# Feed-forward of a decoder layer: up and down blocks interleaved, or in two stages with the products kept in device memory

**Trace summary.** How to read it: one execution, slowest core, us unless ns; L and a number is a source line. 1 busy time by engine, 2 the same in 40 slices (tenths; PEclk the granted TensorE clock), 3 DMA queues, 4 the chain that set the end, 5 groups by cost and what they waited for, 6 DMA issues and landing times.

```text
span 1120.3 us, 18131 instructions
## 1 busy us (share of the span) xinstructions
PE 1099.9 (98%) x6998; PEld 1069.7 (95%) x6998; DVE 792.3 (71%) x1517; ACT 337.1 (30%) x548; POOL 21.3 (2%) x31
## 2 busy tenths in 40 slices
PE   7999999999999999999999999999999999999995
PEld 7999988888999999999999999999999999999994
DVE  6963788998978866657666667665667667576777
ACT  7443445576447211111111111111111111111244
POOL 0100000000000000000000000000000000000004
PEclk9999999999999999999999999999999999999998
DMA  7310210125342111111111111111111111111104
GB/s 250 111 33 30 94 39 20 38 76 209 133 150 77 39 57 39 51 43 56 37 39 55 56 37 37 56 40 54 37 56 37 56 37 41 53 52 43 38 16 152
DMA packets 25323, 72.18 MB, mean 64 GB/s; under 512 B 3488, under 2 KB 10016, under 8 KB 25248
## 3 DMA queue, kind: packets, MB, share of 16 engines
q1 hardware_dynamic: 25136, 71.45, 18.6%
q10 hardware_dynamic: 144, 0.15, 0.1%
HBM read 66.76 MB, written 5.87 MB: 65 GB/s over the span
## 4 chain that ended last, share of the span: by engine, by line
PE 93%; DVE 3%; ACT 1%; DMA 1%; issue 1%; SPq 0%; DVEq 0%
PE psum L1549 72%; PE psum L1756 8%; PE psum L1586 2%; PE psum L1615 2%; PE psum L1616 2%; PE psum L1617 2%; PE psum L1652 1%; PE psum L1702 1%; PE psum L1692 1%; DMA x_sb<-in_x 1%; PE psum L1640 1%; PE psum L1602 1%; DVE zb L1442 0%; DVE h_lo L887 0%; ACT h_hi L577 0%
## 5 line engine op out<-in xcount | busy, mean ns | idle before, releaser
L1549 PE MATMUL psum<-h_hi,w_hi 128*128 128x344 f32 x1176 | 379.1, 322 | 0.0
L1549 PE MATMUL psum<-h_lo,w_hi 128*128 128x344 f32 x1176 | 376.1, 320 | 0.0
L1549 PE MATMUL psum<-h_hi,w_lo 128*128 128x344 f32 x1176 | 376.1, 320 | 0.0
L553 ACT ACTIVATE w_hi<-raw 128x1024 fp32r<-128x1024 f32 x88 | 93.1, 1058 | 443.1 <-PE psum L1549 421.3
L1549 PEld LDWEIGHTS psum<-h_hi,w_hi 128*128 128x128 f32 x1176 | 221.1, 188 | 1.2 <-POOL w_lo L503 0.3
L1549 PEld LDWEIGHTS psum<-h_lo,w_hi 128*128 128x128 f32 x1176 | 221.0, 188 | 0.9
L1549 PEld LDWEIGHTS psum<-h_hi,w_lo 128*128 128x128 f32 x1176 | 221.3, 188 | 0.0
L1358 DVE TENSOR_TENSOR x_sb<-psum,x_sb 128x344 f32<-128x344 f32 x240 | 121.7, 515 | 78.7 <-PE psum L1549 78.6
L1549 PE MATMUL psum<-act_hi,w_lo 128*128 128x344 f32 x480 | 154.4, 322 | 0.0
L1549 PE MATMUL psum<-act_hi,w_hi 128*128 128x344 f32 x480 | 154.0, 321 | 0.0
L1549 PE MATMUL psum<-act_lo,w_hi 128*128 128x344 f32 x480 | 153.7, 320 | 0.0
(11 more groups left out here) (241 smaller groups left out, 1566.7 us busy)
## 6 DMA issues: line engine op xcount, KB each, us to landing
raw<-in_w SPq DMA_DIRECT2D x105, 512.0 KB, 3.2
x_sb<-in_x SPq DMA_DIRECT2D x8, 516.0 KB, 4.9
out_y<-x_sb SPq DMA_DIRECT2D x12, 344.0 KB, 2.5
x_sb<-in_x SPq DMA_DIRECT2D x2, 1376.0 KB, 11.2
x_sb<-in_x SPq DMA_DIRECT2D x4, 344.0 KB, 5.4
raw<-in_w SPq DMA_DIRECT2D x2, 256.0 KB, 4.3
zb<-in_ck SPq DMA_DIRECT2D x1, 512.0 KB, 3.6
zb<-in_cv SPq DMA_DIRECT2D x1, 512.0 KB, 4.5
```

The lines of the kernel that those rows point to most:

```text
L553: nc.scalar.activation(split_hi[split_of(s)][:, :], raw[s % RAW][:, :], ACT.Copy).then_inc(w_hi_ready, 1)
L1549: ins = mm(out, a, b, start=(at == 0), stop=(at == n - 1))
```

**Timings so far.**

| | kernel before |
|---|---|
| time, median of 3 | 1122.42 us |
| span of the profiled execution | 1120.3 us |
| TensorE matmul busy | 1099.9 us (98%), 6998 matmuls |
| VectorE busy | 792.3 us (71%) |
| ScalarE busy | 337.1 us (30%) |
| DMA | 72.18 MB, mean 64 GB/s |
| chain that ended last | PE 93%, DVE 3%, ACT 1%, DMA 1% |
| longest wait of TensorE | 7.2 us, for the first inputs |

**Reference program.**

```python
up = rmsnorm(x, g_ffn) @ w_up                            # (T, 1024) @ (1024, 2 * 2816)
upc, ffn_buf_new = causal_conv(ffn_buf, up, ffn_conv_w)  # depthwise, 3 taps along the tokens
u, gt = jnp.split(upc, 2, axis=-1)
x = x + (jax.nn.silu(gt) * u) @ w_down                   # (T, 2816) @ (2816, 1024)
...
y = rmsnorm(x, g_final)
```

**Patch.** All 44 up slots now come first. The product of each of the first 20 blocks is stored to a new tensor `act_d` in device memory. Then 30 down pairs follow, ten for each token tile: a pair loads its two products for that tile (344 KB) and two down slots of weights, so the down weights of these ten block pairs are loaded three times. The ten pairs of a tile accumulate in eight PSUM banks and are evacuated once. The eleventh pair comes last, as before. The hardware loops are gone: all instructions are written out.

```diff
@@ TensorE @@
-            with pe.Fori(0, LOOPS) as i:
-                up_slot(LOOP_JOB0, LOOP_SLOT0, i)
-                pe.wait_ge(act_split, i * 2 + 2)
-                down_slot(0, LOOP_SLOT0 + 1, i)
-                up_slot(LOOP_JOB0 + 3, LOOP_SLOT0 + 2, i)
-                down_slot(1, LOOP_SLOT0 + 3, i)
-                up_slot(LOOP_JOB0 + 6, LOOP_SLOT0 + 4, i)
-                up_slot(LOOP_JOB0 + 9, LOOP_SLOT0 + 5, i)
+            for c in range(2, 2 * NF):
+                up_slot(FFN_JOB0 + NT * c, FFN_SLOT0 + c)
+            for i in range(DOWNS):
+                down_pair(i)
+            def down_pair(i):
+                t, g = divmod(i, DOWN_PAIRS)
+                e = ENTRIES[i % len(ENTRIES)]
+                pe.wait_ge(act_split, i + 1)
+                for m in range(KD):
+                    s = DOWN_SLOT0 + 2 * i + m // 4
+                    if m % 4 == 0:
+                        w_lo_wait(s)
+                    if g == 0 and t:
+                        pe.wait_ge(down_read, KD * (t - 1) + m + 1)
+                    elif g == 0:
+                        pe.wait_ge(job_read, UP_JOBS_END - 3 + max(m - 4, 0))
+                    for kk in range(2):
+                        wh, wl = wslot(s, kk * 4 + m % 4)
+                        xh, xl = h_hi[:, e + kk, tile(0)], h_lo[:, e + kk, tile(0)]
+                        for p, (a, b) in enumerate(((wh, xh), (wh, xl), (wl, xh))):
+                            ins = mm(down_ps[m], a, b, start=(g == kk == p == 0), stop=(g == DOWN_PAIRS - 1 and kk == 1 and p == 2))
...
@@ SyncE @@
+            def store_act(n):
+                sp.wait_ge(act_ready, n + 1)
+                sp.dma_start(act_d[n], act_f[n % 2]).then_inc(act_stored[n % 2], 16)
+            def load_act(i):
+                t, g = divmod(i, DOWN_PAIRS)
+                for c in range(2):
+                    sp.wait_ge(act_stored[c], 16 * (g + 1))
+                if i >= 2:
+                    sp.wait_ge(act_split, i - 1)
+                sp.dma_start(stage[i % 2], act_d[2 * g:2 * g + 2, :, t * TW:(t + 1) * TW].rearrange("c p t -> p c t")).then_inc(act_landed[i % 2], 16)
+            for s in range(FFN_SLOT0 + RAW, N_SLOTS):
+                q = s - DOWN_SLOT0
+                if 0 <= q < 2 * DOWNS and q % 2 == 0:
+                    load_act(q // 2)
+                load_slot(s)
+                n = (s - FFN_SLOT0 - 6) // 2
+                if s % 2 == 0 and 0 <= n < STORED:
+                    store_act(n)
@@ ScalarE @@
+            def split_act(i):
+                e = ENTRIES[i % len(ENTRIES)]
+                act.wait_ge(act_landed[i % 2], 16 * (i // 2 + 1))
+                if i < len(ENTRIES):
+                    act.wait_ge(job_done, UP_JOBS_END - 2)
+                else:
+                    act.wait_ge(half_done, 2 * (i - len(ENTRIES)) + 2)
+                nc.scalar.activation(h_hi[:, e:e + 2, tile(0)], stage[i % 2], ACT.Copy).then_inc(act_hi_ready, 1)
...
@@ VectorE @@
+            for n in range(NF):
+                if n:
+                    if n > 1:
+                        carry_in(2 * n, pad_g)
+                    for t in range(n == 1, NT):
+                        ffn_evac(n, 0, t, pad_g)
+                gate_half(n)
+                if n:
+                    w_lo_ffn(FFN_SLOT0 + 2 * n + 2)
+                    carry_in(2 * n + 1, pad_u)
+                    for t in range(NT):
+                        ffn_evac(n, 1, t, pad_u)
+                else:
+                    dve.wait_ge(conv_g_ready, 1)
+                up_half(n)
+                if n:
+                    w_lo_ffn(FFN_SLOT0 + 2 * n + 3)
+            for i in range(DOWNS):
+                act_rest(i)
+                if i:
+                    w_lo_ffn(DOWN_SLOT0 + 2 * i)
+                    w_lo_ffn(DOWN_SLOT0 + 2 * i + 1)
+                if i == 1:
+                    last_rest(0)
+                    last_rest(1)
+                if i and i % DOWN_PAIRS == 0:
+                    for m in range(KD):
+                        down_evac(KD * (i // DOWN_PAIRS - 1) + m)
```

More of the change, by code:

```diff
@@ L55 @@
 FFN_SLOT0 = OUT_SLOT0 + NT * KD
[L56 to L59, removed]
+DOWN_PAIRS = NG - 1
+DOWNS = NT * DOWN_PAIRS
+DOWN_SLOT0 = FFN_SLOT0 + 2 * NF
+LAST_SLOT0 = DOWN_SLOT0 + 2 * DOWNS
 N_SLOTS = LAST_SLOT0 + 2
+DOWN_BANK = (3, 4, 5, 6, 7, 0, 1, 2)
+ENTRIES = (0, 2, 6)
+STORED = 2 * DOWN_PAIRS
 K_SLOT, LX_SLOTS, LG_SLOTS, V_SLOT, Q_SLOT0, SC_SLOTS, SU_SLOTS, SB_SLOT0 = 0, (1, 3), (2, 4), 5, 6, (10, 12), (11, 13), 14
@@ L68 @@
 FFN_JOB0 = OUT_JOB0 + NT * KD
[L69 to L70 removed]
+UP_JOBS_END = FFN_JOB0 + 6 * NF
 UNITS = NB * G
@@ L86 @@
 FIN_ADDED = [(t, m) for t, g in FIN_GROUPS for m in g[1:]]
-assert T % NT == 0 and TW % 2 == 0 and TW >= 256 and (PER_SLOT % RAW, PER_SLOT % SPLIT) == (0, 0)
+assert T % NT == 0 and TW % 2 == 0 and TW >= 256 and DOWN_SLOT0 % 4 == FFN_SLOT0 % 4 == 0
 def pe_tasks():
@@ L158, in split_of @@
         return (s - OUT_SLOT0) % 4
-    if s == FFN_SLOT0 + 2:
-        return 2
+    if s >= FFN_SLOT0:
+        return s % 4
     return s % SPLIT
@@ L166, in split_before, with block_of @@
     return max((r for r in range(s) if split_of(r) == split_of(s)), default=None)
+def block_of(s):
+    if s < OUT_SLOT0:
+        return Z_BLOCK[s]
+    if s < FFN_SLOT0:
+        return Z_SLOTS + (s - OUT_SLOT0) % KD
+    base = Z_SLOTS + KD
+    if s < DOWN_SLOT0:
+        g, c = divmod(s - FFN_SLOT0, 4)
+        return base + c if g == 0 else base + 4 + 6 * (g - 1) + (0, 1, 4, 5)[c]
+    q = s - DOWN_SLOT0
+    g, h = (q // 2 % DOWN_PAIRS, q % 2) if s < LAST_SLOT0 else (DOWN_PAIRS, s - LAST_SLOT0)
+    return base + 4 + 6 * g + 2 + h if g < DOWN_PAIRS else base + 4 + 6 * DOWN_PAIRS + h
 def z_job(j):
@@ L197, in __init__ @@
     def __init__(self, eng, sem):
-        self.eng, self.sem, self.n, self.i, self.per = eng, sem, 0, None, 0
+        self.eng, self.sem, self.n = eng, sem, 0
     def __call__(self, ins):
@@ L202, in __call__ @@
         self.n += 1
[L203 to L210, removed]
+        self.eng.wait_ge(self.sem, self.n)
 def build(nc, dram, outs):
@@ L331, in build @@
         y_g, y_u = zflat[:, 2200:2200 + YC], zflat[:, 3300:3300 + YC]
-        act_f = zflat[:, 4400:4400 + T]
-        act_f2 = zflat[:, 6600:6600 + T]
+        act_f = [zflat[:, o:o + T] for o in (4400, 6600)]
+        stage = [att[:, o:o + 2 * TW].rearrange("p (c t) -> p c t", c=2) for o in (0, 2 * TW)]
+        act_d = nc.dram_tensor("act_d", [STORED, P, T], F32)
         psum = ctx.enter_context(nc.psum_tensor("psum", [P, 8 * 512], F32))
         job_ps = [psum[:, 512 * b:512 * b + TW] for b in range(3)]
-        down_ps = [psum[:, 512 * (3 + b):512 * (3 + b) + TW] for b in range(4)]
+        down_ps = [psum[:, 512 * b:512 * b + TW] for b in DOWN_BANK]
         first_ps = job_ps + down_ps[0:3]
@@ L375, in build @@
         scratch_free = sem("scratch_free")
-        conv_g_ready, silu_done, act_ready, act_hi_ready, act_split = sem("conv_g_ready"), sem("silu_done"), sem("act_ready"), sem("act_hi_ready"), sem("act_split")
-        down_done, down_read = sem("down_done"), sem("down_read")
+        conv_g_ready, silu_done, act_ready = sem("conv_g_ready"), sem("silu_done"), sem("act_ready")
+        act_stored = [sem(f"act_stored{p}") for p in range(2)]
+        act_landed = [sem(f"act_landed{p}") for p in range(2)]
+        act_hi_ready, act_split = sem("act_hi_ready"), sem("act_split")
+        last_hi_ready, last_split = sem("last_hi_ready"), sem("last_split")
+        half_done, down_done, down_read = sem("half_done"), sem("down_done"), sem("down_read")
         fin_sq_ready, fin_added, fin_sum_done, fin_root_done = sem("fin_sq_ready"), sem("fin_added"), sem("fin_sum_done"), sem("fin_root_done")
@@ L399, in _, with load_slot @@
             w_dram = dram["w"]
-            def load_slot(s, index, turn=None):
+            def load_slot(s):
                 if s >= RAW:
[L405 to L409, removed]
+                    sp.wait_ge(w_hi_ready, s - RAW + 1)
+                    sp.wait_ge(w_lo_ready, s - RAW + 1)
+                sp.dma_start(raw[s % RAW][:, :], w_dram[block_of(s)]).then_inc(raw_landed[s % RAW], 16)
+            def store_act(n):
[8 more added lines that the diff above has]
+                sp.dma_start(stage[i % 2], act_d[2 * g:2 * g + 2, :, t * TW:(t + 1) * TW].rearrange("c p t -> p c t")).then_inc(act_landed[i % 2], 16)
             for p in range(4):
@@ L441, in _ @@
             for s in range(OUT_SLOT0, FFN_SLOT0 + RAW):
-                load_slot(s, Z_SLOTS + (s - OUT_SLOT0) % KD if s < FFN_SLOT0 else s - OUT_SLOT0)
+                load_slot(s)
                 if s == OUT_SLOT0 + 2:
@@ L458, in _ @@
                         sp.dma_start(outs[nm], src[:, :, :]).then_inc(stored, 16)
[L459 to L469, removed]
+            for s in range(FFN_SLOT0 + RAW, N_SLOTS):
+                q = s - DOWN_SLOT0
+                if 0 <= q < 2 * DOWNS and q % 2 == 0:
+                    load_act(q // 2)
```

(260 more changed lines are left out.)

92 lines of the change are left out of this document (11 added, 81 removed).

**After the run.** Slower: a run takes 0.66% more time than it did.

The changed kernel takes 1129.19 us, the median of four runs (1128.82 to 1130.68), against 1122.06 us for the kernel before in four runs. The ratio is 1.0066 with a 95% interval of 1.0052 to 1.0080: 7.1 us slower. The profiled execution took 1128.82 us, with a span of 1127.1 us.

A forecast was written before the change was run, and what follows sets the result against it. TensorE was taken to bound the feed-forward. 1122.4 + 8.3 (gap) + 2.5 (slow clock) - 1.5 (loop turns) = 1131.7 us; predicted 1131.5 us, 1126 to 1140, with chance 0.90 of slower.

The forecast's parts named there:

- TensorE bounds the feed-forward, and work taken off the other engines is worth nothing: Feed-forward, 450 to 1020 us: 3,617 matmuls without a pause, so work taken off VectorE, queue and evacuations lies off the path.
- The gap, put at 8.3 us: Between up and down stages: TensorE idles behind VectorE's chain, 7.9 us, 8.3 us with handovers, before the first low part.
- The slow clock behind the gap, put at 2 to 3 us: After the gap between the stages: TensorE's clock falls to 0.50 (1.2 GHz), probably costing 2 to 3 us more.
- The loads keep up with a down stage at 185 GB/s: Down stage: 1.4 MB per pair, 185 GB/s, expected to keep up; otherwise the stage loses 20 us or more.
- The turns of the hardware loop in the kernel before: Feed-forward loop of the kernel before: turns cost at most some 2 us (157.6 against 157.1 ns); 1.5 us taken off.
- The way in which it could have ended on the other side: Loop branches and 264 short, separately awaited down groups hide some 12 us, giving 1120 us; chance of faster 0.06.

**Why the prediction was right, and which term was not.**

The main cause of the outcome is a gap of 7.61 us on TensorE between the two stages. VectorE has to evacuate the last up block, convolve it, multiply it and split a weight slot before its program lets it make the low part of the first down pair's product, and TensorE waits for that low part with nothing else to do. With only VectorE's order changed, so that this low part is made ahead of the last convolution, the gap vanished and the kernel took 1119.62 us in place of 1129.19. The slow clock behind the gap added 1.87 us and a faster pace of the matmuls took 2.43 us away, which leaves the 7.1 us measured. The measured 1129.19 us lies inside the forecast's 1126 to 1140.

- **TensorE bounds the feed-forward, and work taken off the other engines is worth nothing: right.** VectorE went from 792 to 737 us busy, the time rose, and the terms below add up without any gain from it.
- **The gap, put at 8.3 us from the durations of VectorE's instructions: right in mechanism, 0.7 us too long.** The durations held (0.51, 0.76, 1.31, 1.23, 1.22 us). But the prediction added 0.4 us of handovers to their sum, while the records of consecutive instructions overlap by up to about 0.1 us: the chain from the evacuation's start to the end of the first low part, 7.5 us, is shorter than the sum of its parts, 7.9 us.
- **The slow clock behind the gap, put at 2 to 3 us without a working: right in mechanism, a little large.** The clock fell to half about 4.4 us into the gap and came back 3.6 us after TensorE's return. It cost 1.87 us (the down stage took 228.56 us with the gap and 226.69 without), and 1.6 us by the kernel whose gap was filled with spare matmuls (1127.66 us). The rows that the term rested on showed less than it said: near the end of the kernel before, TensorE did little for 2 us only and was at work again (1.87 of the 2 us from 1108) when the clock fell.
- **The loads keep up with a down stage at 185 GB/s: right.** It moved 186 GB/s at a DMA share of 0.58 with no wait of TensorE, also in the kernel without the gap, where nothing gave the loads more time.
- **The turns of the hardware loop in the kernel before, counted as 1.5 us that writing the loop out gives back: the step that failed.** It compared two window counts, 3,617 matmuls in 570 us (one every 157.6 ns) and the 382 of this row of the kernel before (one every 157.1 ns), and read the difference as a cost of branches:

```profile
390.00:450.00 60.00, 60.00 (x382) 60.00 (x381) 40.59 (x70) 8.98 (x9) 0.00 (x0) 1.00 0.13 45
```

There was no difference. A window of the profile counts the matmuls that are under way in it, here two more than start in it, since each overlaps the next (its halves of 30 us count 192 each, 384 together), and in 60 us those two make 0.8 ns. By their starts, 380 and 3,615 matmuls, both stretches go at 157.7 ns. Nor is the shorter stretch one without the loop: down groups, which stand inside it, start at 409.5 us. And with the loops written out, the kernel before took 1122.84 us, against 1122.02 with them in the runs beside it, and the stretch of its 4,506 matmuls was as long (711.01 and 710.98 us). That a gain was there all the same, and a larger one, is luck: 2.43 us (710.98 us for these matmuls before, 475.20 + 226.69 + 6.66 = 708.55 us with the gap gone). Most of it comes from the operands: with the down groups reading the moving operands of the changed kernel, that stretch of the kernel before, loops written out, shortened by 1.7 us. The rest, some 0.7 to 0.9 us, lies in the up jobs (by starts 157.45 ns per matmul before, 157.15 after); its cause was not tested.

The sum as measured in the traces: 7.61 + 1.87 - 2.43 = 7.05 us, and the measured medians differ by 7.13. The prediction had 8.3 + 2.5 - 1.5 = 9.3 us. Its three terms missed by 0.7, 0.6 and 0.9 us, all in the direction of a slower kernel, so no errors cancelled.

The way in which it could have ended on the other side, hidden costs of some 12 us in the loops and the short, separately awaited down groups, was wrong: the loops cost nothing that shows, and the groups reached the changed kernel's pace with all their waits kept. But without the gap the new order is indeed 2.4 us faster than the kernel before (1119.62 against 1122.02 us).

**What to carry to other kernels.**

Splitting an interleaved loop into two stages takes away what covered the dependent chain at the end of the first one, so walk each engine's program across the new seam and put whatever the second stage needs first ahead of the first stage's tail: here one reordering on one engine was worth 9.6 us. A gap on TensorE is to be priced with the microseconds at half clock behind it: here 3.6 us, which cost 1.6 to 1.9 us. A pace is to be read from starts, or from windows long enough that the matmuls at their edges don't matter. And a difference of pace within a run of matmuls without waits isn't evidence against whatever code surrounds them; change the suspect alone before counting on it.

**What the runs showed of the hardware.**

- A hardware loop on TensorE with nine turns of 432 matmuls cost nothing that can be measured: the stretch that holds it took 710.98 us with the loops and 711.01 with them written out.
- The pace of back-to-back matmuls of one shape, with no waits, depended on their moving operands: 158.5 ns in the down groups that read `act_hi` and `act_lo`, 157.4 ns in the same groups when they read `h_hi` and `h_lo`. Whether the place of the tiles, the columns or the data does it stays open.
- At half clock the pace went from 157 to 287 ns per matmul of 344 columns (by the starts in the trace behind the gap), so at full clock a matmul here takes more than half of its time at half clock (0.55).
- The clock fell to half 4.4 us after TensorE's last matmul, and came back 3.6 us after its next one; with 44 matmuls put into that gap, which left 0.7 us of it, the clock stayed at full.
